# PLE gate in three passes of rounded halves, the last scatter in half rows, free banks for expert 31, two-step order of transfers

### Which function is being tuned?

```python
def run_block(args):                       # one block of tokens of expert e
    tok, wt, e = args
    xb = hf[tok]
    gu = xb @ w_gate_up[e] + b_gate_up[e]  # 1024 -> 2048
    glu_in = jnp.minimum(gu[:, 0::2], SWIGLU_LIMIT)
    lin = jnp.clip(gu[:, 1::2], -SWIGLU_LIMIT, SWIGLU_LIMIT)
    hid = (lin + 1) * (glu_in * jax.nn.sigmoid(SWIGLU_ALPHA * glu_in))
    y = hid @ w_down[e] + b_down[e]        # 1024 -> 1024
    return y * wt[:, None]
...
x = x + moe_ffn(hf, ...)
hp = rms_norm(x, norm_ple_g[i])
x = x + jax.nn.sigmoid(hp @ w_ple_gate[i]) * (p[i] @ w_ple_proj[i])
return rms_norm(x, norm_final_g)
```

### Which lines change?

The queue takes three orders instead of two: up to expert 11 as before, for experts 12 to 17 half of w_gate_up ahead of w_down and half behind it, from 18 on w_down first. The PLE projection moves from step 30 to step 28. Expert 31 turns its selection into bank 3 and its down product into bank 2 instead of banks 4 and 7, without waiting for the additions of expert 30, and its w_down and w_ple_gate come in four transfers of 1 MiB each. Its scatter, addition, turn and evacuation go by half rows (512 columns). The f32 gate product becomes three products of rounded parts (hi x hi, lo x hi, hi x lo): ScalarE rounds scaled weights and turned activations, VectorE takes the remainder. Scratch of the last part moves to other ring slots, and the path for experts with over 64 tokens is rearranged.

```diff
...
-LATE_GU = 24
+HALF_LATE, LATE_GU = 12, 18
+PROJ_STEP = E - 4
...
-        wpg = ring[:, 16:20, :].rearrange("p s (j n) -> p (s j) n", j=2)
+        wpg = ring[:, 16:20, :].rearrange("p s (j n) -> p s j n", j=2)
...
-        gate_s = ring[:, 0, :].rearrange("p (b n) -> p b n", b=TB)
-        hp_t = mid[:, :].rearrange("p (c b t) -> p c b t", c=KD, b=TB)
+        gate_s = ring[:, 8, :].rearrange("p (b n) -> p b n", b=TB)
+        junk = ring[:, 9, :].rearrange("p (b n) -> p b n", b=TB)
+        hp_hi, hp_lo = (s[0][:, :].rearrange("p (b c t) -> p b c t", b=TB, c=KD) for s in (hfn_split, mid_split))
+        wpg_hi, wpg_lo = ([ring_split[first + u][:, :].rearrange("p (j n) -> p j n", j=2) for u in range(4)]
+                          for first in (0, 16))
...
-            with sp.Fori(2, LATE_GU // 2) as it:
+            with sp.Fori(2, HALF_LATE // 2) as it:
                 for h in range(2):
                     next_gu(2 * it + h, h)
                     next_down(2 * it + h - 2)
+            for e in range(HALF_LATE, LATE_GU):
+                next_gu(e, e % 2, range(0, 2))
+                next_down(e - 2)
+                next_gu(e, e % 2, range(2, 4))
 
             for e in range(LATE_GU, E):
                 next_down(e - 2)
                 next_gu(e, e % 2)
...
-            for e in (E - 2, E - 1):
-                for uu in range(4 // DN_ROW):
-                    sp.wait_ge(gu_used, (E - 2) * KD + 4 * (e - E + 2) + DN_ROW * (uu + 1))
-                    load_down_row(e, uu, 4 * (e - E + 2), (s_dn_last if e == E - 1 else s_dn_late)[uu])
+            for uu in range(4 // DN_ROW):
+                sp.wait_ge(gu_used, (E - 2) * KD + DN_ROW * (uu + 1))
+                load_down_row(E - 2, uu, 0, s_dn_late[uu])
+            for u in range(4):
+                sp.wait_ge(gu_used, (E - 2) * KD + 4 + u + 1)
+                load_down(E - 1, u, s_dn_last[u], 4)
             sp.wait_ge(dn_used, (E - 2) * 4)
-            for u in range(2):
-                sp.dma_start(ring[:, 16 + 2 * u:18 + 2 * u, :].rearrange("p s n -> p (s n)"),
-                             w_ple_gate[u]).then_inc(s_ple_gate[u], 16)
+            for u in range(4):
+                sp.dma_start(slot2(16 + u), two_chunks(w_ple_gate, u)).then_inc(s_ple_gate[u], 16)
...
-            with act.Fori(2, E - 2) as e:
+            with act.Fori(2, PROJ_STEP) as e:
                 act_step(e)
-            act_step(E - 2, proj=True)
+            for e in range(PROJ_STEP, E - 1):
+                act_step(e, proj=e == PROJ_STEP)
...
+            def gate_hi(u, j):
+                act.wait_ge(s_ple_gate[u], 16)
+                act.wait_ge(dn_used, (E - 1) * 4)
+                c = C_PLE + 2 * u + j
+                act.activation(wpg_hi[u][:, j, :], wpg[:, u, j, :], ACT.Copy, scale=consts[:, c:c + 1]).then_inc(wpg_hi_ready, 1)
+            evac_sel(E - 1, 3)
+            evac_y(E - 1, 2)
...
-            for b in range(TB):
-                act.wait_ge(x2_ready, b + 1)
+            def x2_hi(b, half):
+                act.wait_ge(turned, 5 + 2 * b + half)
+                act.activation(hp_hi[:, b, 4 * half:4 * half + 4, :].rearrange("p c t -> p (c t)"),
+                               bank(4 + 2 * b + half), ACT.Copy).then_inc(hp_hi_ready, 1)
+            gate_hi(0, 0)
+            gate_hi(0, 1)
+            x2_hi(0, 0)
+            x2_hi(0, 1)
+            gate_hi(1, 0)
+            gate_hi(1, 1)
+            x2_hi(1, 0)
+            x2_hi(1, 1)
+            for u in (2, 3):
+                for j in range(2):
+                    gate_hi(u, j)
...
-            def down(n, scattered, landed, first=16, arrivals=s_dn):
+            def down(n, scattered, landed, first=16, arrivals=s_dn, to=7):
...
-                    if u % DN_ROW == 0:
-                        pe.wait_ge(arrivals[u // DN_ROW], landed)
+                    if u % (4 // len(arrivals)) == 0:
+                        pe.wait_ge(arrivals[u * len(arrivals) // 4], landed)
...
-                            last = mm(bank(7)[SLOTS * half:SLOTS * (half + 1), :], hid4[:, k // 4, k % 2, k // 2 % 2, :],
+                            last = mm(bank(to)[SLOTS * half:SLOTS * (half + 1), :], hid4[:, k // 4, k % 2, k // 2 % 2, :],
...
-            with pe.Fori(1, E // 2 - 1) as it:
+            with pe.Fori(1, PROJ_STEP // 2) as it:
                 for h in range(2):
                     pe_step(2 * it + h, h, it * 16 + 16 * GU_ROW)
-            pe_step(E - 2, 0, 8 * E + 16 * (GU_ROW - 1), proj=True)
...
             scatter(E - 2, E - 1, E)
-            turn_sel(E - 1, E)
-            down(E - 1, E, 16, 4, s_dn_last)
-            scatter(E - 1, E, E)
+            pe.wait_ge(gut_read, E)
+            turn_sel(E - 1, 0, 3)
+            pe.wait_ge(hid_ready, E)
+            down(E - 1, 0, 16, 4, s_dn_last, 2)
...
-            pe.wait_ge(x2_ready, 1)
-            turn_x(0, range(KD))
-            for b in range(TB):
-                pe.wait_ge(turned_out, 5 + b)
+                    down(n, n + 1, i * 16 + 16, 4, s_dn_extra)
+                    pe.wait_ge(y_ready, n + 1)
+                    pe.wait_ge(sel_ready, n + 1)
+            pe.wait_ge(y_ready, E)
+            pe.wait_ge(sel_ready, E)
+            pe.wait_ge(added, 2 * E)
+            for b in range(TB):
+                for half in range(2):
+                    s = slice(SLOTS * half, SLOTS * (half + 1))
+                    mm(bank(4 + 2 * b + half), sel[s, b * P:(b + 1) * P], y_sb[s, :], True, True).then_inc(last_scat, 1)
+            def turn_x2(b):
+                for half in range(2):
+                    pe.wait_ge(x2_ready, 2 * b + half + 1)
+                    turn_x(b, range(4 * half, 4 * half + 4))
+            def gate(b, n, u):
+                pe.wait_ge(wpg_lo_ready, 2 * u + 2)
+                pe.wait_ge(hp_lo_ready, 2 * b + u // 2 + 1)
+                for j in range(2):
+                    last = three(bank(2 * b + n), wpg_hi[u][:, j, n * BANK:(n + 1) * BANK],
+                                 wpg_lo[u][:, j, n * BANK:(n + 1) * BANK], hp_hi[:, b, 2 * u + j, :],
+                                 hp_lo[:, b, 2 * u + j, :], u == 0 and j == 0, u == 3 and j == 1, True)
+                if u == 3:
+                    last.then_inc(gate_done, 1)
+            turn_x2(0)
+            for u in range(2):
                 for n in range(2):
-                    for k in range(KD):
-                        pe.wait_ge(s_ple_gate[k // 4], 16)
-                        last = mm(bank(2 * b + n), hp_t[:, k, b, :], wpg[:, k, n * BANK:(n + 1) * BANK],
-                                  k == 0, k == KD - 1)
-                    last.then_inc(gate_done, 1)
-                    if b == 0 and n == 0:
-                        pe.wait_ge(x2_ready, 2)
-                        turn_x(1, range(KD))
+                    gate(0, n, u)
+            turn_x2(1)
+            for u in range(2):
+                for n in range(2):
+                    gate(1, n, u)
+            for b in range(TB):
+                for n in range(2):
+                    for u in (2, 3):
+                        gate(b, n, u)
...
             add_back(E - 1)
-            add_back(E)
-            dve.wait_ge(added, 2 * E + 2)
...
-            for b in range(TB):
-                dve.memset(stat(4 + b), 0.0).then_inc(x2_ready, 1)
-            for b in range(TB):
-                turned_evac(4 + b, b, C_PLE, hp_t[:, :, b, :])
+            def last_add(b, half):
+                cols = slice(half * BANK, (half + 1) * BANK)
+                dve.wait_ge(last_scat, 2 * b + half + 1)
+                tt(acc[:, b, cols], acc[:, b, cols], bank(4 + 2 * b + half), ALU.add).then_inc(x2_ready, 1)
+            def gate_lo(u, j):
+                dve.wait_ge(wpg_hi_ready, 2 * u + j + 1)
+                c = C_PLE + 2 * u + j
+                stt(out=wpg_lo[u][:, j, :], in0=wpg[:, u, j, :], scalar=consts[:, c:c + 1],
+                    in1=wpg_hi[u][:, j, :].bitcast(F32), op0=ALU.mult, op1=ALU.subtract).then_inc(wpg_lo_ready, 1)
+            def x2_lo(b, half):
+                dve.wait_ge(hp_hi_ready, 2 * b + half + 1)
+                part = slice(4 * half, 4 * half + 4)
+                tt(hp_lo[:, b, part, :].rearrange("p c t -> p (c t)"), bank(4 + 2 * b + half),
+                   hp_hi[:, b, part, :].rearrange("p c t -> p (c t)").bitcast(F32), ALU.subtract).then_inc(hp_lo_ready, 1)
+            last_add(0, 0)
+            last_add(0, 1)
+            gate_lo(0, 0)
+            gate_lo(0, 1)
+            x2_lo(0, 0)
+            x2_lo(0, 1)
+            last_add(1, 0)
+            last_add(1, 1)
+            gate_lo(1, 0)
+            gate_lo(1, 1)
+            x2_lo(1, 0)
+            x2_lo(1, 1)
+            for u in (2, 3):
+                for j in range(2):
+                    gate_lo(u, j)
+            for b in range(TB):
...
-        "b_down": f("b_down", E, D), "w_ple_gate": units("w_ple_gate", chunks=4), "w_ple_proj": f("w_ple_proj", PLE, D),
```

(69 more changed lines are left out.)

### What did one profiled run look like?

One profiled execution on the slowest core, in us unless ns is written; L12 is line 12 of the kernel. 1 busy time (PEld: TensorE's weight loads), 2 busy tenths in 40 slices (PEclk: granted clock), 3 DMA queues, 4 the chain that ended last, 5 costly groups with the idle time before them and its releaser, 6 DMA issues.

```text
span 1148.1 us, 13553 instructions
## 1 busy us (share of the span) xinstructions
PE 1063.7 (93%) x5354; PEld 474.9 (41%) x5354; DVE 356.7 (31%) x608; ACT 203.7 (18%) x312; POOL 21.7 (2%) x34
## 2 busy tenths in 40 slices
PE   7999998999999999999999999999999999999877
PEld 6998973333333333333333333333333333333333
DVE  5548655133322222222222222222223332220313
ACT  4346522011111111111111011101111111111124
POOL 1230000000000000000000000000000000000000
PEclk9999999899999999999999999999999999999989
DMA  8675699899999999999999999999999999999920
GB/s 319 235 305 183 261 403 373 351 427 428 428 429 429 428 429 428 428 429 429 428 429 429 428 429 429 428 429 428 388 423 429 429 429 429 428 428 426 426 92 37
DMA packets 37848, 440.92 MB, mean 384 GB/s; under 512 B 4352, under 2 KB 7296, under 8 KB 8640
## 3 DMA queue, kind: packets, MB, share of 16 engines
q1 hardware_dynamic: 37248, 438.86, 91.2%
q10 hardware_dynamic: 576, 1.72, 0.4%
HBM read 437.95 MB, written 2.62 MB: 384 GB/s over the span
## 4 chain that ended last, share of the span: by engine, by line
PE 50%; DMA 45%; DVE 3%; ACT 1%; issue 1%; SPq 0%; DVEq 0%; ACTq 0%
PE ps L656 47%; DMA ring<-in_w_down 40%; DMA ring<-in_w_gate_up 4%; PE ps L896 1%; DMA ring<-in_w_o_pool 1%; DVE ring_split L1015 1%; PE ps L853 1%; ACT ring_split L460 0%; DMA ring<-in_w_in 0%; PE ps L785 0%; PE ps L860 0%; DVE acc L1233 0%; PE ps L752 0%; DVE ring L1028 0%; DVE ring L1052 0%
## 5 line engine op out<-in xcount | busy, mean ns | idle before, releaser
L656 PE MATMUL ps<-ring,xg 128*64 128x512 f32 x2048 | 450.4, 597 | 5.3 <-DMA ring<-in_w_gate_up 4.4
L656 PE MATMUL ps<-ring,mid 128*64 128x512 f32 (+1 forms) x1088 | 262.2, 602 | 46.8 <-DMA ring<-in_w_down 45.5
L656 PEld LDWEIGHTS ps<-ring,xg 128*64 128x64 f32 x2048 | 144.4, 138 | 307.4 <-issue 297.5
L1203 DVE TENSOR_TENSOR xg<-ps,consts 128x512 f32<-128x512 f32 x32 | 22.1, 691 | 653.7 <-PE ps L853 653.7
L656 PEld LDWEIGHTS ps<-ring,mid 128*64 128x64 f32 (+1 forms) x1088 | 82.1, 141 | 204.1 <-issue 135.5
L566 ACT ACTIVATE gu_sb<-ps 128x1024 f32<-128x1024 f32 x32 | 32.8, 1024 | 456.0 <-PE ps L656 456.0
L1233 DVE TENSOR_TENSOR acc<-acc,ps 128x1024 f32<-128x1024 f32 x66 | 77.3, 1212 | 11.1 <-PE ps L656 11.1
L656 PE MATMUL ps<-acc_split,ring_split 128*128 128x256 f32 x384 | 70.3, 284 | 2.1 <-DVE ring L1028 2.1
L576 ACT ACTIVATE y_sb<-ps 128x512 f32<-128x512 f32 x32 | 19.1, 598 | 258.5 <-PE ps L656 258.5
L656 PE MATMUL ps<-y_sb,sel 64*128 64x512 f32 x256 | 63.6, 615 | 0.7 <-ACT y_sb L576 0.7
L656 PE MATMUL ps<-hfn,pick 128*64 128x512 f32 x256 | 61.8, 604 | 0.8 <-DVE pick L1190 0.8
(11 more groups left out here) (166 smaller groups left out, 591.4 us busy)
## 6 DMA issues: line engine op xcount, KB each, us to landing
ring<-in_w_gate_up SPq DMA_DIRECT2D x120, 2048.0 KB, 24.8
ring<-in_w_down SPq DMA_DIRECT2D x62, 2048.0 KB, 25.5
ring<-in_w_gate_up SPq DMA_DIRECT2D x16, 1024.0 KB, 9.6
ring<-in_w_in SPq DMA_DIRECT2D x15, 1024.0 KB, 5.3
ring<-in_w_out SPq DMA_DIRECT2D x4, 1024.0 KB, 4.8
ring<-in_w_down SPq DMA_DIRECT2D x4, 1024.0 KB, 11.5
ring<-in_w_ple_gate SPq DMA_DIRECT2D x2, 2048.0 KB, 39.5
ring<-in_w_o_pool SPq DMA_DIRECT2D x2, 1024.0 KB, 8.2
```

Of the source, the lines that this page charges most:

```text
L656: return pe.matmul(o, l, r, start=start, stop=stop, **kw)
L1203: tt(xg[:, h, :, :].rearrange("p (a c) s -> p a c s", a=2), bank(6).rearrange("p (c a s) -> p a c s", c=4, a=2), consts[:, C_FFN:C_FFN + K ...
```

### What were the times without the change?

| what | before |
|---|---|
| median of 3 runs | 1147.7 us (1146.64 to 1149.09) |
| the profiled execution | 1149.83 us, span 1148.1 us |
| TensorE busy | 1063.7 us (93% of the span) |
| VectorE, ScalarE busy | 356.7 us (31%), 203.7 us (18%) |
| DMA | 440.92 MB, mean 384 GB/s over the span |
| chain that ended last | PE 50%, DMA 45%, DVE 3%, ACT 1%, issue 1% |
| granted TensorE clock, mean | 0.988 |

### Faster or slower?

New time over old: 0.9872, so faster.

The changed kernel takes 1134.59 us (median of 4 runs, 1134.38 to 1134.76). Beside it the kernel before took 1148.39 us (median of 4, 1146.64 to 1152.74); the ratio is 0.9872, 95% interval 0.9856 to 0.9887. The spans of the profiled executions are 1132.6 and 1148.1 us.

The account below looks back on a forecast made before the run. The weight stream was taken to bound the kernel from about 330 us, then TensorE's chain with VectorE and ScalarE to set the end. Terms summed to -14.2 us; with 1 us given back, 1134.5 us, range 1130 to 1140.

Parts of the forecast that it names:

- The pause of the stream: Weight stream at the switch of order: the old switch costs some 3.1 us, the two-step order no pause: -3.1 us.
- The PLE projection: Step 30: it loses 7.4 us of projection, but w_down of expert 30 then arrives late, so only 2.5 is gained.
- Expert 31 in free banks: Expert 31's down product: skips two additions (2.27) and a turn (0.41), runs in 7.0 instead of 8.74: together -4.4 us.
- Half rows: Way from expert 31's down product to the first gate product: from 8.8 to about 6.1 us, -2.7.
- The gate product: PLE gate: 96 rounded products at 0.23 us, 21.9, plus waits for splits, about 25 us: -5.3.
- The end behind the gate: After the gate: ScalarE's tables, squares and roots no longer hide behind TensorE, gate halves under 3 us apart: +3.8 us.
- The 1 us for TensorE at the low clock: New gaps in TensorE's work: 1 us given back because it runs there at the low clock.
- The way to the other side: Strongest way to be slower: both new switches pause the stream (+3.1), rounded products at half clock (21.9); near 1152 us; slower 0.02.

### Why was the prediction right in its sum, and where its parts were not?

**The cause.** The kernel became faster by 13.8 us in the medians (15.8 when both kernels were run again; 15.0 in the traces, counted from where the weight stream becomes the limit) because four pieces of the chain of waits became shorter, and not because the gate became cheaper. By the traces: 3.7 us of the weight stream arriving earlier, 2.4 from the moved PLE projection, 4.4 between the ends of the down products of experts 30 and 31, and 4.5 from the latter to the end (47.1 us before, 42.6 after). One part of the changed kernel was undone at a time. In the traces a direct switch of the transfer order cost 3.2 us, the projection back in step 30 cost 2.4, and the wait for the additions of expert 30 cost 5.7. With the f32 gate product put back, whole rows in place of half rows cost 3.5. (In the medians, which are of different rounds, it is 3.8, 1.9, 4.8 and 4.7.) The f32 gate product alone gave nothing back (1134.03 us beside 1134.59 and 1134.97).

**The pause of the stream (forecast -3.1): right.** The forecast read the pause off two stretches at 356 and 369 GB/s and held that a half step keeps w_gate_up rows in the queue ahead of each w_down. After the change the stream runs at 428 and 429 GB/s through both new switches. With one direct switch at expert 18 the pause is back there (297 GB/s for 10 us, 3.1 us) and the time from there to the end grows as much, by 3.2 us.

**The PLE projection (forecast: 2.5 of its 7.4 us): right.** With the projection back in step 30 the kernel took 1136.44 us and its trace, counted from where the stream becomes the limit, 2.4 us more. The reading behind it was to ask where the stream would stop TensorE next: without the 7.4 us TensorE runs into the arrival of expert 30's w_down, and the trace after shows just that: TensorE waits for the stream for 0.76 us at expert 31's w_gate_up and for 0.96 and 1.15 us ahead of the two halves of that w_down product, the last time until 1074.30.

**Expert 31 in free banks (forecast -4.4): right, 16.4 to 12.1 us from the end of expert 30's down product to the end of expert 31's.** 2.7 of it are additions and a turn, the rest is clock. Before, TensorE had been idle for 4.19 us, the granted clock was 0.57 over the next 4 us, and the product took 8.74 us. With the additions out of the way it is idle for 1.52 us, the clock is 1.00 and the product takes 7.10. Putting the wait back brought 4.20 us of idling, a clock of 0.50 from 1086 to 1092 us, and 9.67 us. The Trainium skill, in "TensorE: Matmul & The Clock Gate" (What's actually happening), has the gate's two levels as 1.2 and 2.4 GHz, the lower after idling; by the traces that is the direction here.

**Half rows (forecast: -2.7 on the way from expert 31's down product to the first gate product): right in its sum by luck, as three things make it up.** The way went from 8.8 to 6.2 us. With the f32 gate product in the changed kernel it is 4.1 with half rows and 6.8 with whole rows, so the half rows themselves gain 2.7. Another 2.0 (8.8 to 6.8) came without them: in the kernel before, the read of the list of extra experts takes 1.3 us there, and the turns take 1.99 us instead of 1.11. The splits of weights and activations, which VectorE has to do ahead of the first rounded product, cost 2.1 of it again:

```profile
1091.85 1.28 DVE L1373 TENSOR_TENSOR acc<-acc,ps 128x512 f32<-128x512 f32 x2 [6.78 <-PE ps L694]
...
1093.05 2.47 DVE L1378 SCALAR_TENSOR_TENSOR ring_split<-ring,consts,ring_split 128x1024 fp32r<-128x1024 f32 x2
...
1095.44 1.28 DVE L1384 TENSOR_TENSOR mid_split<-ps,hfn_split 128x512 fp32r<-128x512 f32 x2
```

This is the timeline of the kernel after; in brackets is the idle time before and what ended it. Between the additions and the first product at 1096.27 stand two remainders of w_ple_gate and the first of the activations.

**The gate product (forecast -5.3): 30.2 to 25.7 us, but no gain of the kernel.** This is where the forecast's account fails: of the 5.3 for the shorter product it took back 3.8 at the end and kept 1.5 as a gain, while the f32 product in the same frame ends the kernel as early (42.3 us from expert 31's down product to the end, 42.6 with the rounded passes). A rounded product of 512 columns took the 0.23 us that was forecast, and three replace one f32 product of 0.87 us (20.84 us for 24 of them in the changed kernel with the f32 gate), so TensorE does save 0.2 us on each of 32, less two waits for splits inside the product (1.12 and 1.07 us). The Trainium skill, in "FP8 and Floating Point Precision" (TensorE Precision Notes), counts a true f32 product as four passes; 0.87 / 0.23 = 3.8 comes near that. But the f32 gate in the changed kernel takes 29.3 us against 25.7, and the 3.6 us between them go back at either end: 2.1 for the splits ahead, 1.8 behind, where ScalarE's work no longer hides behind TensorE.

**The end behind the gate (forecast +3.8): right in kind, mis-sized; it grew by 2.7, from 8.1 to 10.7 us.** The forecast held that ScalarE's tables, squares and roots would no longer hide behind TensorE. The timeline of ScalarE after the change shows it:

```profile
1113.85 1.28 ACT L676 ACT_TABLE_LOAD   x1 [0.69 <-PE ps L694]
1115.14 0.69 ACT L676 ACTIVATE ring<-ps,small 128x512 f32<-128x512 f32 x1
1116.53 0.69 ACT L676 ACTIVATE ring<-ps,small 128x512 f32<-128x512 f32 x1 [0.69 <-PE ps L694]
1117.23 1.28 ACT L678 ACT_TABLE_LOAD   x1
...
1121.00 1.28 ACT L686 ACT_TABLE_LOAD   x1
...
1123.01 1.25 ACT L676 ACTIVATE ring<-ps,small 128x512 f32<-128x512 f32 x2
```

Sigmoid, square root and sigmoid again need a table load of 1.28 us each. ScalarE comes to the sigmoids of the second block of tokens at 1123.01, 1.1 us behind TensorE's last product; with the f32 gate it comes to them 0.8 us ahead of TensorE's last product. The Trainium skill, in "ScalarE: Activation LUTs" (What ACT_TABLE_LOAD costs), has 1283 ns for the load, as here, and 1380 ns for a drain beside it; here the second load starts 0.01 us after the sigmoid before it, and no such time is to be seen.

**The 1 us for TensorE at the low clock (forecast +1.0): not there in the profiled execution.** From 1092 to 1119 us the granted clock was 1.00, where the kernel before had 0.88 and 0.74. When the same kernel was run again, the clock was 0.79 from 1098 to 1106 us, and the time from the stream's limit to the end came to the same 773.1 us. By the traces the turns behind the first pieces of the gate began at the same place in both, 743.9 us into that time (1103.38 - 359.52 and 1104.47 - 360.58), so the slower products there filled time in which TensorE otherwise waited for splits (1.12 us in the first execution, none in the second).

**The way to the other side (forecast: 1152 us, with pauses at both new switches and the rounded products at half clock)** did not occur: neither pause appeared, and the clock held or its fall was hidden.

The forecast's sum, -14.2 + 1.0 = -13.2, is 0.6 us short of the medians' 13.8 and 1.8 short of the traces' 15.0. That it came so near is in part luck: the gate product fell by 4.5 instead of 5.3, the end grew by 2.7 instead of 3.8, and these two misses nearly cancel.

Some things stay open. 0.6 us of the earlier stream are not accounted for. From the end of expert 31's down product to the end, the kernel before takes 47.1 us and the changed kernel with f32 gate and whole rows 45.9. These 1.2 us are 2.0 less ahead of the gate and 0.8 more behind it; the earlier read of the list of extra experts and the new order of the gate's pieces both lie in them, and neither was tried alone. Nor were the four transfers of 1 MiB for w_ple_gate and expert 31's w_down; neither chain of waits has a wait on these transfers.

### What carries over to other kernels?

When a stage is made cheaper on one engine, build the same frame with the old stage as well: here 3.6 us less of TensorE in the gate were paid back by the splits ahead of it and by ScalarE behind it, and only the frame (free banks, half rows) was shown to be worth something. Before a queue's order is changed, list for each transfer what must have been used before it may be issued; here a direct change of order put the transfers of two experts to the same slots behind one another and stopped the stream for 3.1 us, and a step by halves didn't. And work moved out of a late stage counts only as far as that stage then doesn't run into the stream: ask what would end the next wait.

### What did the runs show of the hardware?

- Behind 4.20 us without a product the granted clock was 0.50 from 1086 to 1092 us (the changed kernel with the wait put back); over gaps of 1.5 and 1.6 us it stayed at 1.00. The same product of 32 records took 9.67 and 7.10 us.
- The clock may differ between two executions of one kernel at the same place: behind the same gap of 2.43 us ahead of the first gate product it was 1.00 in one, and 0.79 from 1098 to 1106 us in the other. The time from where the stream becomes the limit to the end, 773.1 us, did not change with it.
- An f32 product of 512 columns with 128 rows and columns of weights takes 0.87 us, a rounded one 0.23.
